# Ordering the loads of an expert loop by when buffers come free, and laying its gate map by block

## The edit

`wdr` is laid as chunk, block, partition, expert row, token: each block's store writes runs of 32 rows x 128 tokens that are contiguous in DRAM for a partition, and the load of four rows gathers, for each partition, four pieces of 4 x 128 elements. `wg` has the block as its first free dimension, and the multiply at L1133 reads it through a view. On SyncE's queue, `xc`, `ug` and `vg` are issued at fixed steps, in the order of the waits for their buffers. `wg` is loaded on Pool's queue, at every fourth step, up to seven steps ahead; the score loads and the stores and reloads of `acc` on that queue get fixed steps too. The conversions are spread otherwise over the earlier stages: none in the first one.

```diff
-    wdr = nc.dram_tensor("wdr", [NCH, 128, 128, 512], BF16, kind="Internal").ap()
+    wdr = nc.dram_tensor("wdr", [NCH, 4, 128, 128, 128], BF16, kind="Internal").ap()
...
-                            convert(e, 0, 8)
...
-                            convert(e, 8, 18)
+                            convert(e, 0, 10)
...
-                        convert(e, 18, 24)
+                        convert(e, 10, 16)
...
-                                convert(e, 24 + 10 * (a - 1), 24 + 10 * a)
+                                convert(e, 16 + 12 * (a - 1), 16 + 12 * a)
...
-                        convert(e, 54, 64)
+                        convert(e, 52, 64)
...
-            wg = [sbuf(s2, "wg%d" % i, [128, 4, 512], BF16) for i in range(3)]
+            wg = [sbuf(s2, "wg%d" % i, [128, 4, 4, 128], BF16) for i in range(3)]
...
-                e.tensor_tensor(out=hh[S // 8 % 2][:, S % 8, :], in0=gl[S % 3][:], in1=wg[q % 3][:, S % 4, :], op=ALU.mult).then_inc(sem("hm_done"), 1)
+                e.tensor_tensor(out=hh[S // 8 % 2][:, S % 8, :].rearrange("p (b t) -> p b t", b=4), in0=gl[S % 3][:].rearrange("p (b t) -> p b t", b=4),
+                                in1=wg[q % 3][:, :, S % 4, :], op=ALU.mult).then_inc(sem("hm_done"), 1)
...
-                            e.dma_start(out=wdr[b // 4, i1s, :, (b % 4) * 128:(b % 4 + 1) * 128].rearrange("a p t -> p a t"),
-                                        in_=stage[:, i1s, :]).then_inc(sem("w_st"), 16)
+                            e.dma_start(out=wdr[b // 4, b % 4, :, i1s, :], in_=stage[:, i1s, :]).then_inc(sem("w_st"), 16)
```

SyncE's queue:

```diff
                     e.wait_ge(sem("uv_cast"), 16 * 64)
-                    for q in range(NSTEP // 4):
-                        c, qc = q // 32, q % 32
-                        if qc == 0:
-                            if c >= 2:
-                                e.wait_ge(sem("a_psum"), 128 * (c - 1))
-                            e.dma_start(out=xc[c % 2][:], in_=xts[c]).then_inc(sem("xc_in%d" % (c % 2)), 16)
-                        for G in (2 * q, 2 * q + 1):
+                    for T in range(-8, NSTEP):
+                        if T % 128 == 108 or T == -8:
+                            c = (T + 20) // 128
+                            if c < NCH:
+                                if c >= 2:
+                                    e.wait_ge(sem("a_psum"), 128 * (c - 1))
+                                e.dma_start(out=xc[c % 2][:], in_=xts[c]).then_inc(sem("xc_in%d" % (c % 2)), 16)
+                        if T % 2 == 0 and 0 <= (T + 6) // 2 < NSTEP // 2:
+                            G = (T + 6) // 2
                             if G >= 4:
                                 e.wait_ge(sem("a_psum"), 2 * (G - 3))
                             e.dma_start(out=ug[G % 4][:].rearrange("p k n -> p (k n)"), in_=udr[(G % 64) * 128:(G % 64 + 1) * 128, :]).then_inc(sem("ug_in%d" % (G % 4)), 16)
-                        if q >= 4:
-                            e.wait_ge(sem("pv_psum"), 8 * (q // 2 - 1))
-                        e.dma_start(out=vg[q % 4][:].rearrange("p a d -> p (a d)"), in_=vdr[qc * 128:(qc + 1) * 128, :]).then_inc(sem("vg_in%d" % (q % 4)), 16)
-                        if qc == 0:
-                            e.wait_ge(sem("w_st"), 16 * ND * 4 * (c + 1))
-                        if q >= 3:
-                            e.wait_ge(sem("hm_done"), 4 * (q - 2))
-                        e.dma_start(out=wg[q % 3][:], in_=wdr[c, 4 * qc:4 * qc + 4].rearrange("a p t -> p a t")).then_inc(sem("wg_in%d" % (q % 3)), 16)
+                        if T % 8 == 1 and T >= 1:
+                            g = (T - 1) // 8
+                            if g >= 2:
+                                e.wait_ge(sem("pv_psum"), 8 * (g - 1))
+                            for q in (2 * g, 2 * g + 1):
+                                e.dma_start(out=vg[q % 4][:].rearrange("p a d -> p (a d)"), in_=vdr[(q % 32) * 128:(q % 32 + 1) * 128, :]).then_inc(sem("vg_in%d" % (q % 4)), 16)
```

Pool's queue (`store_chunk` and the loop over blocks go out):

```diff
+                    e.dma_start(out=s_sb[:].rearrange("p l n -> p (l n)"), in_=scs[0:128, :]).then_inc(sem("s_in"), 16)
+                    for T in range(-LEAD, NSTEP + 16):
+                        for b, p in front(T):
+                            if p == 27 and b + 1 < NB:
+                                e.wait_ge(sem("fe"), NF * b + 11)
+                                e.dma_start(out=s_sb[:].rearrange("p l n -> p (l n)"), in_=scs[(b + 1) * 128:(b + 2) * 128, :]).then_inc(sem("s_in"), 16)
+                        if T % 4 == 1 and T >= -7 and (T + 7) // 4 < NSTEP // 4:
+                            q = (T + 7) // 4
+                            if q % 32 == 0:
+                                e.wait_ge(sem("w_st"), 16 * ND * 4 * (q // 32 + 1))
+                            if q >= 3:
+                                e.wait_ge(sem("hm_done"), 4 * (q - 2))
+                            e.dma_start(out=wg[q % 3][:], in_=wdr[q // 32, :, :, 4 * (q % 32):4 * (q % 32) + 4, :].rearrange("b p a t -> p b a t")).then_inc(sem("wg_in%d" % (q % 3)), 16)
+                        c = T // 128 - 1
+                        for tb in range(4):
+                            r0 = (4 * c + tb) * 128
+                            if c >= 0 and T % 128 == 4 + 2 * tb:
+                                e.wait_ge(sem("acc_done"), 128 * c + 120 + 2 * tb + 2)
+                                e.dma_start(out=out[r0:r0 + 128, :], in_=acc[:, tb, :]).then_inc(sem("out_st%d" % tb), 16)
+                            if 0 <= c < NCH - 1 and T % 128 == 7 + 2 * tb:
+                                e.wait_ge(sem("out_st%d" % tb), 16 * (c + 1))
+                                e.dma_start(out=acc[:, tb, :], in_=hs[r0 + 512:r0 + 640, :]).then_inc(sem("acc_in%d" % tb), 16)
```

## The computation

```python
s = jnp.einsum('thkd,hknd->thkn', q, sub_keys)
vals, idx = lax.top_k(s, 16)
cand = (vals[:, :, 0, :, None] + vals[:, :, 1, None, :]).reshape(t, 8, 256)
best, pos = lax.top_k(cand, 16)
expert = i1 * 128 + i2                       # from idx and pos
gate = jax.nn.softmax(best, axis=-1)
a = jnp.einsum('cd,ced->ce', xb, u_tab[eb])
w = gate * jax.nn.gelu(a)
out = jnp.einsum('ce,ced->cd', w, v_tab[eb])
```

## The kernel as it stood

| | before |
|---|---|
| time, median of 3 | 4135.62 us (4135.53 to 4256.52) |
| the profiled execution's own time | 4129.61 us |
| its span, slowest core | 4128.1 us |
| spans of the 8 cores | 4100.6 to 4128.1 us |
| granted TensorE clock, core 0 | 0.835 of full |
| TensorE busy | 2807.5 us (68%) |
| VectorE busy | 2146.7 us (52%) |
| ScalarE busy | 1071.5 us (26%) |
| Pool busy | 283.3 us (7%) |
| DMA queue used by SyncE's loads | 398.66 MB, 150224 packets |
| DMA queue used by L1370 | 67.11 MB, 263168 packets |

### One profiled run, no edit

How to read it: one execution, slowest core, us unless ns; L and a number is a source line. 1 busy time by engine, 2 the same in 40 slices (tenths; PEclk the granted TensorE clock), 3 DMA queues, 4 the chain that set the end, 5 groups by cost and what they waited for, 6 DMA issues and landing times.

```text
span 4128.1 us, 47032 instructions; the slowest of 8 cores (4100.6 to 4128.1 us)
## 1 busy us (share of the span) xinstructions
PE 2807.5 (68%) x13972; PEld 1310.8 (32%) x14224; DVE 2146.7 (52%) x5992; ACT 1071.5 (26%) x1773; POOL 283.3 (7%) x376
## 2 busy tenths in 40 slices
PE   1142965555598412277797787897787897788988
PEld 0111432222243111133343343343343343334433
DVE  7824234544322199975665665675565664222222
ACT  1110244444224222331231232232231232111111
POOL 7500120100220000000000000000000000000000
PEclk9765986677798655588998898899898998899999
DMA  3559978870695403256446455446556445554443
GB/s 79 77 92 120 121 95 95 105 82 1 100 141 194 168 26 87 74 182 195 152 164 203 155 204 188 159 166 202 166 191 204 154 153 183 178 185 187 153 179 138
DMA packets 453063, 587.92 MB, mean 142 GB/s; under 512 B 295120, under 2 KB 378192, under 8 KB 429776
## 3 DMA queue, kind: packets, MB, share of 16 engines
q1 hardware_dynamic: 150224, 398.66, 26.8%
q0 software_dynamic: 39424, 119.12, 19.7%
q10 hardware_dynamic: 263168, 67.11, 6.7%
HBM read 561.34 MB, written 176.16 MB: 179 GB/s over the span
## 4 chain that ended last, share of the span: by engine, by line
PE 36%; DMA 10%; ACTq 9%; DVE 6%; issue 3%; ACT 1%; SPq 0%; DVEq 0%; POOL 0%; POOLq 0%
PE P L1116 19%; PE P L1104 16%; ACTq L1370 9%; DMA wg<-wdr 8%; PE P L1317 2%; DVE acc L1143 1%; DMA wdr<-stage 1%; DMA acc<-hs 1%; DVE o L1301 0%; DVE o L1303 0%; DMA s_sb<-scs 0%; DVE o L1306 0%; ACT stage L1327 0%; DVE idxu L1164 0%; SPq L1396 0%
## 5 line engine op out<-in xcount | busy, mean ns | idle before, releaser
L1116 PE MATMUL P<-vg,hh 128*128 128x512 bf16 x3982 | 1028.3, 401 | 383.4 <-DVE acc L1143 375.0
L1104 PE MATMUL P<-xc,ug 128*128 128x512 bf16 x4017 | 993.2, 388 | 4.2 <-issue 0.2
L1124 ACT ACTIVATE gl<-P 128x512 bf16<-128x512 f32 x512 | 303.1, 597 | 1773.6 <-PE P L1104 1355.0
L1133 DVE TENSOR_TENSOR hh<-gl,wg 128x512 bf16<-128x512 bf16 x512 | 213.5, 417 | 916.0 <-DMA wg<-wdr 526.0
L1116 PEld LDWEIGHTS P<-vg,hh 128*128 128x128 bf16 x4096 | 398.4, 101 | 840.5 <-issue 476.4
L1104 PEld LDWEIGHTS P<-xc,ug 128*128 128x128 bf16 x4096 | 411.4, 101 | 519.1 <-issue 68.0
L1143 DVE TENSOR_TENSOR acc<-P,acc 128x512 f32<-128x512 f32 x512 | 351.4, 686 | 184.7 <-PE P L1116 157.4
L1317 PE MATMUL P<-o 128*128 128x128 bf16 x2048 | 210.3, 241 | 210.4 <-DVE o L1306 135.2
L1327 ACT CAST stage<-P 128x512 bf16<-128x512 f32 x512 | 288.2, 584 | 187.2 <-PE P L1317 102.0
L1317 PEld LDWEIGHTS P<-o 128*128 128x128 bf16 x2048 | 160.8, 106 | 311.5 <-issue 227.7
L1306 DVE TENSOR_TENSOR o<-o,itg 128x4096 bf16<-128x4096 bf16 x64 | 145.9, 2279 | 0.0
(11 more groups left out here) (253 smaller groups left out, 3030.0 us busy)
## 6 DMA issues: line engine op xcount, KB each, us to landing
ug<-udr SPq DMA_DIRECT2D x256, 512.0 KB, 7.5
vg<-vdr SPq DMA_DIRECT2D x128, 1024.0 KB, 9.2
wdr<-stage ACTq DMA_DIRECT2D x64, 1024.0 KB, 18.3
wg<-wdr SPq DMA_DIRECT2D x128, 512.0 KB, 10.3
udr<-peer_u POOLq DMA_DIRECT2D x32, 1024.0 KB, 51.8
vdr<-peer_v POOLq DMA_DIRECT2D x32, 1024.0 KB, 61.0
scs<-w_ga SPq DMA_DIRECT2D x16, 1024.0 KB, 5.0
s_sb<-scs POOLq DMA_DIRECT2D x16, 1024.0 KB, 6.2
```

The costliest lines, as they stand in the source:

```text
L1104: t = e.matmul(P[S % 3][:], lhsT=ug[G % 4][:, k, (S % 2) * 128:(S % 2 + 1) * 128], rhs=xc[c % 2][:, k, :], start=k == 0, stop=k == 7)
L1116: t = e.matmul(P[3 + V % 2][:], lhsT=hh[g % 2][:, i, tb * 128:(tb + 1) * 128], rhs=vg[(2 * g + i // 4) % 4][:, i % 4, dh * 512:(dh + 1) * ...
L1124: e.activation(out=gl[S % 3][:], in_=P[S % 3][:], func=AF.Gelu).then_inc(sem("gl_done"), 1)
L1133: e.tensor_tensor(out=hh[S // 8 % 2][:, S % 8, :], in0=gl[S % 3][:], in1=wg[q % 3][:, S % 4, :], op=ALU.mult).then_inc(sem("hm_done"), 1)
```

## Forecast, written ahead of the run

TensorE, with holes, was taken to bound the loop. 4128 - 45 (lead) - 470 (loop) gives 3613, plus 100 for what stays, about 3715 us; range 3650 to 3830, faster by over 2%: 0.96.

## Timing with the edit

Faster: a run takes 10.2% less time than it did.

| | before | after |
|---|---|---|
| times | 4135.53, 4135.62 us | 3690.99, 3736.16 us |
| ratio | | 0.898, 95% interval 0.8745 to 0.9214 |
| the profiled execution's own time | 4129.61 us | 3736.16 us |
| its span, slowest core | 4128.1 us (core 0) | 3734.4 us (core 3) |
| spans of the 8 cores | 4100.6 to 4128.1 us | 3642.7 to 3734.4 us |

Faster by about 10%.

A forecast was written before the change was run, and what follows sets the result against it.

The forecast's parts named there:

- The two causes: In the loop: VectorE waiting 526.0 us for the gate tile, and ScalarE idle 343.8 us by issuing map stores; most of 470 us.
- the lead: Before the loop: four blocks pay about 9 us each for store issue, besides a faster landing; 45 us saved.
- the 100 us: Put back for VectorE's uneven work per step, acc's reload between chunks, the clock below full between stalls, Pool's descriptor work.
- The late gate tile: In the loop: VectorE's 526.0 us, 61 waits for the gate tile, queued on SyncE behind vg's load, should go.
- The stores that hold ScalarE: At L1370: issuing four map stores leaves ScalarE idle 343.8 us in 12 places; 8 KB runs should make issue short.
- the cadence: In the loop: one step every 3.7 us between stalls, 512 steps 1890 us against 2357 us; gap about 470 us.
- 1887 + 100: The loop's forecast: 2357 us less 470 us, with some 100 us back in for losses that stay.
- The conversions: The moved table conversions: counted as zero.
- The other side: Pool's slow descriptors and in-order waits stall the loop 4 us or more per 128 loads; near 4150 us; within 2%: 0.03.
- the 3613 us: Whole kernel: 4128 us less 45 us ahead of the loop and 470 us in it, before some 100 us back.

## Review

### Why the prediction held

It gave 3715 us (3650 to 3830) for a kernel that took 3691 and 3736 us, and a gain of some 420 us where 399 to 445 were measured. The two causes that it named are the ones that the runs show. One term of its sum, the lead, was mis-sized, and the 100 us that it put back in for losses that stay came out near the right size for other reasons than it gave, which is luck.

- **The late gate tile.** The first of the two things to which the prediction put most of the loop's loss was the `wg` load, which stands on SyncE's queue behind the wait for `vg`'s buffer, once per group of eight steps. The order of the loads is the main cause of the gain. The new order with the old layout of the map took the time from some 4145 to 3847 us, about 300 us; moving only that load ahead of `ug` and `vg` in the old loop took it to 3970 us, and VectorE's waits for `wg` from 526.0 us to 27.5 us.
- **The stores that hold ScalarE.** It expected the issue of a block's four map stores to become short with 8 KB runs. It did: 27.33 us before where a timeline shows it, 4.25 us after, and ScalarE's idle time by issue fell from 343.8 to 24.1 us. This is the smaller cause. What the layout is worth depends on the order of the loads: about 75 us by itself in the old loop, 147 us with `wg` early, and 110 to 155 us on top of the full new order (3847 to 3691 and 3736 us). So the two parts are not a sum. Where a load still comes late, the store, now in flight all at once, makes it later still: 15.72 us of waiting in one place of the kernel with the layout alone.
- **Using the cadence instead of the waits.** Adding the two waits (526 + 344 us) would have given about twice the gain; the prediction took the time per step between stalls, 3.7 us, times 512. The loop went from 2357 us to 1980 us where this sum had 1887 + 100. Part of what the time per step takes in and TensorE's waits do not is the clock: in the loop TensorE stood idle 394 us before and 93 us after, and was busy 1964 and 1887 us with the same matmuls.
- **What stays (100 us).** The loop took 93 us more than the 1887 us, so the size was right, but the list was not. VectorE's uneven work per step was counted twice: 3.7 us a step are 29.6 us per group of eight, and that is what the 36 groups with router work and no store take (29.6 us); the last 15, without router work, take 27.4 us, some 33 us less in all. What stays is mostly a wait that was not named. `stage` is one buffer, and its store lands 26 us after its issue in the place that a timeline shows, where the next block writes it five steps (18 us) later; from 1750 us on ScalarE waited 119.3 us for it, 12 times, and the 12 groups with a store take 37.5 us, some 95 us above 29.6 in all. The start and the end of the loop make up the rest, some 30 us. The reload of `acc` held VectorE 14.1 us in 8 places, Pool took 0.75 us for each gate-tile load and VectorE waited for one of them, 7.5 us, and the clock was 0.95 to 1.00 in every 100 us of the loop from 1900 us on.
- **The lead, 45 us.** This term, the gain ahead of the loop, was mis-sized. It read the issue and the slower landing of four blocks' stores off the chain before the loop. The loop's first matmul comes only 1 to 31 us earlier by core, 16 us on average, and 16 us between the slowest cores of both kernels (1770.7 and 1754.7 us). VectorE was busy 308.8 of the 350 us from 1400 to 1750 us before and 315.5 us (another core) after, with its router work: the stores were on the chain of waits there, but next to an engine that had little slack to give.
- **The conversions, counted as zero.** The prediction put the moved conversions of U and V at nothing. The router's first operation starts at 1429.4 us before and 1428.8 us after on core 0. On core 3 it starts 6 us later (1416.5 and 1422.1 us). Close to zero it is.
- **The other side, Pool's queue too slow.** The prediction's way to fail was that each of the 128 gate-tile loads stalls the loop by 4 us and the time stays near 4150 us (512 us on top of the 3613 us that its sum has before the 100 would be 4125). Not so: the 128 loads cost Pool 96.0 us in all, 0.75 us each, land in 5.1 us, and VectorE waited once for them, 7.5 us. But the second queue brought nothing either: with the same steps and `wg` on SyncE's queue the kernel took 3653 to 3668 us, against the change's 3691 and 3736 us (from different sittings, in which the kernel before differs by at most 20 us among those runs); there ScalarE waited 52.7 instead of 119.3 us for `stage`. The Trainium skill, "DMA: Bandwidth & Descriptors", section "Issuing engines are not separate DMA queues", says that the transfers of all issuing engines share the same 16 DMA engines and interleave, so that a second issuer saves only issue time. These runs agree: an extra issuer brought nothing once the order was right.

TensorE's clock came along with the shorter stops, and is about a fifth of the loop's gain. After a stop its matmuls run at the lower of its two levels, 1.2 instead of 2.4 GHz: in the kernel before, eight matmuls that follow a stop of 9.28 us took 3.57 us, where eight at full clock are 1.73 us. The chain's row of those eight, and the window around them (busy us of TensorE, its weight loads, VectorE, ScalarE and Pool, then granted clock, DMA share, GB/s):

```profile
2511.03 3.57 PE P L1116 x8
```

```profile
2508.00:2516.00 8.00, 4.97 (x15) 1.94 (x16) 6.14 (x21) 1.57 (x3) 0.00 (x0) 0.57 0.68 174
```

The loop as a whole, before (core 0) and after (core 3), of TensorE alone:

```profile
1770.00:4128.00 2358.00, 1963.69 (x9557) 0.92 0.51 176
```

```profile
1754.00:3734.00 1980.00, 1886.52 (x9753) 0.98 0.65 208
```

At a granted clock of 0.98 instead of 0.92 TensorE's busy time in the loop fell by 77 us for the same work, and its idle time fell by 301 us; together they are the loop's 378 us. (Of the kernel before, 2% of the matmul records are missing on this core; on core 4, where none is, it is busy 1971 us.) A part of the loop, before and after, the second of TensorE alone:

```profile
2300.00:2500.00 200.00, 158.63 (x780) 73.90 (x795) 115.75 (x377) 48.76 (x81) 4.75 (x9) 0.89 0.56 189
```

```profile
2300.00:2400.00 100.00, 92.06 (x483) 0.97 0.76 240
2400.00:2500.00 100.00, 96.55 (x527) 1.00 0.67 206
```

The granted clock goes from 0.89 to 0.97 and 1.00 in this stretch, as TensorE's stops in the loop go from 79 behind VectorE (375.0 us) to 11 behind the copy to `stage` (79.8 us), about one per block. The Trainium skill, "TensorE: Matmul & The Clock Gate", section "What's actually happening", says that activity releases the throttle. By that rule fewer stops raise the clock, and the trace agrees.

### What to carry to other kernels

On an in-order DMA queue, a load is as late as the latest wait ahead of it: order the issues by when their buffers come free, and issue each as early as its buffer allows. Here moving one load ahead of another's wait gave 175 us, and spreading all of them at fixed steps, with that load on a queue of its own, some 120 us more. Look for the wait first, before giving a load a queue of its own; the same order on one queue was no slower (3653 to 3668 us against 3691 and 3736 us).

When a change makes a transfer's issue short, its bytes arrive all at once. Ask which load or buffer they will meet: the same layout was worth 75 us in front of late loads and 147 us once one of them was early. And for a bottleneck with many short holes, the time per step between them times the number of steps gave the loop within 90 us here (1890 for 1980 us), where the two waits added up to more than twice what the loop gained (870 for 378 us).

### What the runs showed of the hardware

- The time that ScalarE is held by issuing a store of many small pieces differs with the loads beside it: the same four stores of 256-byte pieces held it 343.8 us in 12 places in the old loop, 349.7 us with one load moved, and 271.1 us with the loads spread over the steps.
- With 8 KB runs the same 4 MB are issued in 3 to 4 us instead of some 27 us, but landing shortens much less: in the loop the median from issue to landing of one of the four stores is 20.3 us before and 15.5 us in the change.
- In the change, the groups with a store take 36 to 38 us on cores 2 to 5 and 31 to 32 us on cores 0, 1, 6 and 7, with the same program. With the `wg` loads on SyncE's queue all eight cores take 29 to 31 us. Why those four are slower with Pool's queue is open.
